# Two-layer encoder with attention and a routed mixture of experts: buffers in order of release, a shorter router, weights on GpSimd, and split last blocks

## The chip, the cores and the metric

The kernel runs on one core of a Trainium2 chip. Times are device microseconds (us). The kernel before takes 744.83 us, the median of 3 runs (744.15 to 745.65).

## The reference, cut to what matters

256 tokens of width 1024 go through two layers in float32. Attention reads three groups of columns of `h @ w_in`; the router sends each token to the two best of eight experts in the best of four groups; the 32 experts' weights are read whole.

```python
for l in range(2):
    h = rms_norm(x, attn_norm[l])
    u = split(h @ w_in[l])                       # 2080 columns
    o = concat(mla(u), windowed_gqa(u), differential(u))
    x = x + o @ w_out[l]
    t = rms_norm(x, ffn_norm[l])
    g = argmax(t @ w_rg + b_rg)                  # one group of 4
    e = top2((t @ w_re + b_re)[group g])         # two of its 8 experts
    w = softmax(top2 values) * softmax(group logits)[g]
    x = x + sum over e of w_e * (silu(t @ w_gate[e]) * (t @ w_up[e])) @ w_down[e]
return rms_norm(x, final_norm)
```

## The kernel before, in words

The program is written engine by engine in the order in which each engine runs it; semaphores join the engines, and nothing reorders the work. Float32 matmuls appear in the trace as two instructions each (x2).

**Weights.** One ring of ten buffers (`ring`, `UNIT` = 4096 columns, 2 MB each) takes every large weight through SyncE's (SP's) queue, in the order of `pass_loads`. A layer's experts are 48 units: eight rounds (i = 0 to 7) of four experts, each round four units of gate and up weights and two of down weights. The first ten units of a layer go where attention's own tiles lie. Their transfers wait on `freed_attn`, which PE (TensorE) raises four times in a layer; each later unit waits on `freed`, raised when PE has read the unit that was in its buffer. `landed` is what PE waits for in turn.

**Attention** is a loop of 24 steps (`t_`) over 20 score maps: PE makes the scores of a map (L678), DVE (VectorE) the row maxima, ACT (ScalarE) the exponentials, DVE scales them, PE transposes them (L709), ACT or DVE copies the transpose, PE multiplies it with the values (L737, and L744 for the differential heads). Between those PE runs pieces of other products: `project_in(9, ...)` (L584, by the table `FILL`) and `project(j, k)`, the output projection (L663), block j of the output and slice k of the contraction, eight slices each. After the loop come the remaining projections, the transposes of the differential heads (L756), and the transposes of the new x for the router (`turn_h`, L541).

**Router.** PE multiplies with the router's weights (`logit_ps`, L771). DVE finds the group, masks, finds two experts, and writes `member`, one column for each bin of slots. PE sums `member` over the tokens into ranks (L783 to L787); DVE turns them into `key` and then `pick`, a 0/1 matrix that puts a token in a slot; PE gathers the tokens by it (L551), DVE scales the result (L1356, `gather_out`), and the first matmul of the experts (L807, `gate_up`) follows. A bin has 32 slots for one expert (a narrow round: four experts side by side on the PE array), or 64 slots for a pair (a wide round: the matmuls run twice). A whole pass over the 48 units is repeated while any bin has more tokens than slots.

**Experts.** gate_up (L807), SiLU on ACT, product on DVE, transposes, down projection in two halves of 512 columns (L821, `project_down`), copies of each half (DVE L1409, ACT L991), and `scatter` (L834), which adds the rows back to the tokens in four PSUM banks. These banks are started from x (`start_from_x`, L571). At a layer's end the banks are copied into x; at the end of the program x is squared and summed by ACT (token tile 0) and DVE (tile 1), GpSimd (POOL) makes the reciprocal root in two instructions for each tile (L1008, L1010), DVE multiplies with it and the gain, and two transfers take the result out.

## Time and profile before

| | us |
|---|---|
| median of 3 runs | 744.83 |
| the profiled execution's own time | 743.16 |
| its span, first to last instruction | 741.4 |
| PE busy in the span | 652.0 |
| DVE / ACT / POOL busy | 203.9 / 130.8 / 34.8 |
| bytes moved | 234.57 MB |

The span holds layer 0's attention up to about 150 us, its router to 173 us, its experts to 370 us, then the same for layer 1 up to 732 us, and an end of 9 us. A row of the timeline gives the start, the duration, the engine, the line and operation, the names written and read, how many instructions were merged, and in brackets how long the engine sat idle before it and what ended that. A row of the windows gives the busy time of each engine in a stretch (with its count of instructions), the granted clock of TensorE, the busy share of the 16 DMA engines, and GB/s. The granted clock is 1.00 at 2.4 GHz and 0.50 at 1.2 GHz.

### The profile page before, as it was taken

How to read it: one execution, taken by the hardware profiler on the slowest of the kernel's cores; microseconds unless marked ns; L12 is line 12 of the kernel's file. 1: busy time of each engine (PE TensorE's matmuls, PEld its weight loads, DVE VectorE, ACT ScalarE, POOL GpSimd, SP SyncE). 2: the span in 40 equal slices, each digit the busy share in tenths (PEclk: the TensorE clock that was granted, in tenths of full speed). 3: DMA queues.
4: the chain of work that ended last, by engine and by line, in shares of the span. 5: the costliest groups of instructions: out<-in, count | busy, mean ns of one | idle time of the engine just before them, and what ended most of it. 6: DMA issues, size and time to landing. Idle time of an engine off the chain costs nothing.

```text
span 741.4 us, 9437 instructions
## 1 busy us (share of the span) xinstructions
PE 652.0 (88%) x3622; PEld 344.4 (46%) x3622; DVE 203.9 (27%) x671; ACT 130.8 (18%) x375; POOL 34.8 (5%) x79
## 2 busy tenths in 40 slices
PE   6999988979999857867799998899799999999873
PEld 4566645456444322423255665455554443444321
DVE  2042674262111110100120447733511111102113
ACT  1023573002000000000102245710110001001001
POOL 1040000000000000000001300000000000000001
PEclk9999998989999998999999999999799999999998
DMA  9930058387999999999994000945899999999992
GB/s 372 427 128 1 0 206 362 113 331 322 430 427 428 428 427 429 427 426 429 423 428 189 1 1 0 390 190 208 348 400 428 429 428 427 425 428 428 426 429 118
DMA packets 18047, 234.57 MB, mean 316 GB/s; under 512 B 2000, under 2 KB 2128, under 8 KB 2768
## 3 DMA queue, kind: packets, MB, share of 16 engines
q1 hardware_dynamic: 17856, 233.87, 75.1%
q8 instruction: 29, 0.48, 0.3%
q14 instruction: 18, 0.15, 0.1%
q10 hardware_dynamic: 144, 0.07, 0.0%
HBM read 232.89 MB, written 1.05 MB: 316 GB/s over the span
## 4 chain that ended last, share of the span: by engine, by line
PE 68%; DMA 22%; DVE 5%; issue 1%; ACT 1%; POOLq 1%; DVEq 1%; SPq 0%; ACTq 0%
DMA ring<-expert_units_dram 21%; PE banks L584 15%; PE banks L807 12%; PE banks L663 8%; PE banks L821 7%; PE banks L551 6%; PE banks L834 6%; PE banks L678 2%; PE banks L614 2%; PE banks L709 2%; PE banks L621 1%; PE banks L737 1%; PE banks L541 1%; PE banks L744 1%; PE banks L571 1%
## 5 line engine op out<-in xcount | busy, mean ns | idle before, releaser
L807 PE MATMUL banks<-ring,shared 128*32 128x512 f32 (+1 forms) x1024 | 143.2, 623 | 24.7 <-DMA ring<-expert_units_dram 24.2
L584 PE MATMUL banks<-ring 128*128 128x384 f32 (+2 forms) x320 | 115.7, 514 | 2.1 <-DVE ring L1095 2.1
L807 PEld LDWEIGHTS banks<-ring,shared 128*32 128x32 f32 (+1 forms) x1024 | 38.6, 117 | 115.7 <-issue 74.5
L821 PE MATMUL banks<-ring,shared 128*32 128x512 f32 (+1 forms) x512 | 71.3, 607 | 20.1 <-DMA ring<-expert_units_dram 12.4
L584 PEld LDWEIGHTS banks<-ring 128*128 128x128 f32 x320 | 59.6, 190 | 46.7 <-issue 23.8
L1396 DVE SCALAR_TENSOR_TENSOR shared<-shared,cc,banks 128x256 f32<-128x256 f32 x19 | 9.1, 481 | 165.6 <-ACT shared L986 165.6
L663 PE MATMUL banks<-ring,shared 128*128 128x512 f32 x96 | 47.3, 636 | 0.4 <-ACT ring L947 0.4
L821 PEld LDWEIGHTS banks<-ring,shared 128*32 128x32 f32 (+1 forms) x512 | 19.3, 115 | 60.4 <-issue 35.1
L551 PEld LDWEIGHTS banks<-shared,x 128*128 128x128 f32 x320 | 40.5, 202 | 13.1 <-issue 11.5
L986 ACT ACTIVATE shared<-banks,slot_rs 128x256 f32<-128x256 f32 x19 | 9.0, 474 | 192.2 <-PE banks L807 192.1
L1356 DVE TENSOR_TENSOR shared<-banks,cst 128x512 f32<-128x512 f32 x36 | 24.9, 692 | 62.7 <-PE banks L551 62.3
L551 PE MATMUL banks<-shared,x 128*128 128x128 f32 x320 | 41.9, 288 | 0.0
L551 PEld LDWEIGHTS banks<-ms,x 128*128 128x128 f32 x256 | 30.7, 195 | 10.4 <-issue 10.4
L834 PE MATMUL banks<-shared,ms 128*128 128x512 f32 x64 | 31.5, 614 | 3.2 <-DVE shared L1409 1.8
L551 PE MATMUL banks<-ms,x 128*128 128x128 f32 x256 | 32.3, 281 | 0.0
L834 PE MATMUL banks<-shared 128*128 128x512 f32 x64 | 30.9, 606 | 0.0
L947 ACT ACTIVATE ring<-banks,nmax 128x256 f32<-128x256 f32 x56 | 26.1, 472 | 26.6 <-DVE nmax L1186 26.1
L1095 DVE SCALAR_TENSOR_TENSOR ring<-banks,rs,cst 128x256 f32<-128x256 f32 (+4 forms) x48 | 15.9, 393 | 51.6 <-ACT ring L902 45.4
L663 PEld LDWEIGHTS banks<-ring,shared 128*128 128x128 f32 x96 | 18.6, 206 | 19.2 <-issue 18.5
L991 ACT COPY shared<-banks 128x512 f32<-128x512 f32 x16 | 9.4, 585 | 92.2 <-PE banks L821 92.2
L1008 POOL TENSOR_SCALAR rs<-ssq 128x1 f32<-128x1 f32 x10 | 3.0, 298 | 479.1 <-ACT shared L887 457.8
L1186 DVE TENSOR_REDUCE nmax<-banks 128x2 f32<-128x512 f32 x28 | 19.2, 686 | 13.9 <-PE banks L678 13.7
(187 smaller groups left out, 609.6 us busy)
## 6 DMA issues: line engine op xcount, KB each, us to landing
ring<-expert_units_dram SPq DMA_DIRECT2D x96, 2048.0 KB, 26.0
ring<-in_w_in_dram SPq DMA_DIRECT2D x16, 1040.0 KB, 25.0
ring<-in_w_out_dram SPq DMA_DIRECT2D x4, 2048.0 KB, 31.4
ring<-in_w_up_dram SPq DMA_DIRECT2D x2, 1632.0 KB, 30.0
cst<-const_dram SPq DMA_DIRECT2D x1, 1116.5 KB, 22.7
x<-in_x_dram SPq DMA_DIRECT2D x2, 512.0 KB, 4.3
out_dram<-ring SPq DMA_DIRECT2D x2, 512.0 KB, 2.7
g_fin<-in_final_norm_dram SPq DMA_DIRECT2D x1, 512.0 KB, 33.9
```

What stands on the lines that cost most here:

```text
L551: mm = pe.matmul(ps[:, bank, (k - k0) * P:(k - k0 + 1) * P], x[:, tt, k * P:(k + 1) * P], pick[n % 2][:, tt, :], start=(tt == 0), stop=(tt ...
L584: mm = pe.matmul(ps[:, bank, 0:w], hT[:, k, tt * P:(tt + 1) * P], win[:, k, c0:c0 + w], start=(k == 0), stop=(k == KD - 1))
L614: mm = pe.matmul(ps[:, bank, 0:288], lowT[:, c, tt * P:(tt + 1) * P], wq[:, c, half * 288:(half + 1) * 288], start=(c == 0), stop=(c == 2))
L663: mm = pe.matmul(ps[:, WOUT_BANKS[j], :], o_chunk(k)[:, j // 2 * P:(j // 2 + 1) * P], wout[:, k, j % 2 * 512:(j % 2 + 1) * 512], start=(k ...
L678: mm = pe.matmul(ps[:, m % 4, qt * T:(qt + 1) * T], MAPS[m][0](qt), MAPS[m][1], start=True, stop=True)
L807: mm = pe.matmul(ps[r0:r0 + w, gu_bank(l, i, j // 2), :].rearrange("p (w f) -> p w f", w=2), hTg[i % 2][:, k, r0:r0 + w], unit_gu(n)[:, k ...
L821: mm = pe.matmul(ps[r0:r0 + w, 4 + half, :], hidT[which][:, c, r0:r0 + w], unit_down(6 * i + 4 + half)[:, 2 * which + j, c, :], start=(whi ...
L834: mm = pe.matmul(ps[:, 2 * tt + half, :], pickT[i % 2][:, tt * P:(tt + 1) * P], y_sb[:, half, :], start=False, stop=False, skip_group_chec ...
L947: i = act.activation(prob[t_ % 4][:, qt, :], src, ACT.Exp, bias=nmax[:, t_, qt:qt + 1], accum_out=psum_[:, t_, qt:qt + 1])
L1095: return dve.scalar_tensor_tensor(out=out_, in0=src, scalar=rs[:, tt:tt + 1], in1=cs, op0=ALU.mult, op1=ALU.mult)
L1186: i = dve.tensor_reduce(nmax[:, t_, :], v, AX, ALU.max, negate=True)
L1356: dve.tensor_tensor(hTg[n % 2][:, k0:k0 + 4, :], ps[:, bank, :].rearrange("p (k s) -> p k s", k=4), lay(g_ffn, l)[:, k0:k0 + 4].unsqueeze( ...
```

## The change

1. The ring's buffers are taken in another order (`BUF`), and `freed_attn` is raised five times in a layer, at other places. Two buffers wait on the second (in `project(2, 2)`), one each on the third, fourth and fifth.
2. In the attention loop `FILL` runs in steps 3 to 7 and not 3 to 8; the last rotary embedding of the differential keys and its copy of values are made one step sooner; four of the slices of `project(0, k)` move from steps 14 to 17 to steps 16 to 19 (`OUT_STEPS`). After the loop two projections stand behind the transposes of the differential heads; `turn_h(l, 1, 0)` comes two projections sooner, and both tiles' logits run together.
3. The sum of squares of token tile 1 ahead of the router is made by ACT and not by DVE.
4. The router's weights are padded to 40 columns: 4 group logits, 4 with a bias of -3e38, 32 expert logits. DVE masks the 32 expert logits with -3e38 outside the group and takes the top two of 32 at once.
5. The chain for the gate weights (L1314 to L1322) goes to POOL, with a power of -1 for the reciprocal. DVE applies the weights after `routed`, and PE waits for that (`weighed`) before its first `turn_pick`.
6. Three of the four `start_from_x` stand behind the logits; the ranks are 3 matmuls and not 5.
7. Rounds of layer 1 are other sets of experts (`ROUNDS`), one of them wide and not three. From the inputs, layer 0 has at most 31 tokens on an expert; in layer 1 the pair (1, 7) has 63 and the pair (28, 30) has 51 of 64 slots, and each other expert at most 29 of 32.
8. A layer's last two units are laid out, loaded, multiplied and scattered in blocks of 256, 256, 256, 128 and 128 columns.
9. After the last layer x isn't copied out first: ACT squares the PSUM banks, DVE multiplies them with the final gain, POOL joins the halves' sums, ACT and DVE scale half of the columns each, and four transfers take the result.

```diff
-QUAD = (2, 0, 3, 1, 4, 7, 5, 6)
-WIDE = ((), (0, 1, 7))
+    ((8, 9, 10, 11), (1, 7, 28, 30), (12, 13, 14, 15), (3, 4, 5, 6), (16, 17, 18, 19), (0, 2, 29, 31), (20, 21, 22, 23), (24, 25, 26, 27)))
+WIDE = ((), (1,))
...
-BUF = [n % NBUF for n in range(NUNIT)]
+BUF = [(0, 1, 2, 3, 4, 9, 5, 6, 7, 8)[n % NBUF] for n in range(NUNIT)]
+BLOCKS = ((0, 0, 256), (0, 256, 512), (1, 0, 256), (1, 256, 384), (1, 384, 512))
+BLOCK_BANKS = (4, 5, 6, 7, 4)
...
-                        sp.wait_ge(s["freed_attn"], 4 * l + (1, 1, 1, 1, 1, 2, 3, 3, 4, 3)[BUF[n]])
+                        sp.wait_ge(s["freed_attn"], 5 * l + (1, 1, 1, 1, 1, 2, 3, 4, 5, 2)[BUF[n]])
...
-                    if j == 3 and k == 0:
+                    if (j, k) in ((2, 2), (3, 3)):
                         mm.then_inc(s["freed_attn"], 1)
...
-                FILL = {3: (0, 1), 4: (1, 2), 5: (2, 3), 6: (3, 5), 7: (5, 6), 8: (6, 8)}
+                FILL = {3: (0, 2), 4: (2, 3), 5: (3, 4), 6: (4, 6), 7: (6, 8)}
+                OUT_STEPS = (12, 13, 16, 17, 18, 19)
...
+                pe.wait_ge(s["hT_sb"], 8 * l + 5)
+                start_from_x(0, 0).then_inc(s["freed_attn"], 1)
+                turn_h(l, 1, 1)
+                logits(0)
+                logits(1)
+                start_from_x(0, 1).then_inc(s["freed_attn"], 1)
+                start_from_x(1, 0)
+                start_from_x(1, 1)
                 pe.wait_ge(s["member_ready"], l + 1)
-                pe.matmul(ps[:, 5, 0:NBIN], tri, member[:, 0, :], start=True, stop=True)
-                pe.matmul(ps[:, 5, 64:64 + NBIN], ones, member[:, 0, :], start=True, stop=False)
...
+                pe.matmul(ps[:, 5, 2 * NBIN:3 * NBIN], ones, member[:, 1, :], start=True, stop=False, skip_group_check=True)
+                pe.matmul(ps[:, 5, 0:2 * NBIN], tri, member[:, :, :], start=False, stop=False, skip_group_check=True)
+                pe.matmul(ps[:, 5, NBIN:3 * NBIN], ones, member[:, 0:1, :].broadcast_to([P, 2, NBIN]),
+                          start=False, stop=True, skip_group_check=True).then_inc(s["rank_ps"], 1)
...
+                        if i == NIT - 1:
+                            pe.wait_ge(s["hidTa_sb"], u + 1)
+                            down_block(0)
+                            down_block(1)
+                            pe.wait_ge(s["pickT_sb"], u + 1)
+                            for m in range(2, 5):
+                                scatter_block(u, m - 2)
+                                down_block(m)
+                            scatter_block(u, 3)
+                            scatter_block(u, 4)
+                            continue
...
+                rms_rows((3 * l + 2, 3 * l + 3), 0)
+                pool.wait_ge(s["rt_exp"], 2 * l + 2)
...
+                pool.tensor_scalar(wts[:, 2, :], wts[:, 1, :], 1.0, None, ALU.add)
...
+                pool.tensor_tensor(wts[:, 2, :], wts[:, 2, :], gsum[:, :], ALU.mult)
+                pool.tensor_tensor(wts[:, 3, :], wts[:, 2, :], nhalf[:, 8:10], ALU.pow)
+                pool.tensor_tensor(wts[:, 3, :], wts[:, 3, :], rs[:, :], ALU.mult)
+                pool.tensor_tensor(wts[:, 4, :], wts[:, 3, :], wts[:, 1, :], ALU.mult).then_inc(s["wts_ready"], 1)
...
+            for half in range(2):
+                act.wait_ge(s["acc1_ready" if half else "acc0_ready"], act.snap(passes) * NIT)
+                for tt in range(TT):
+                    if tt == 1:
+                        act.wait_ge(s["fin_gain"], 2 * half + 1)
+                    act.activation(junk, ps[:, 2 * tt + half, :], ACT.Square, accum_out=fssq[:, half, tt:tt + 1]).then_inc(s["fin_sq"], 1)
```

On PE, in the attention loop, this is what stands in a row in steps 14 to 18, before (L709 transposes the probabilities, L663 is the output projection, L737 and L744 multiply with the values, L678 makes scores):

```order
L709 MATMUL banks<-cst,ring 128x128 x4
L663 MATMUL banks<-ring,shared 128x512 x2
L737 MATMUL banks<-ring 64x256 x4
L678 MATMUL banks<-ring 128x256 x8
L709 MATMUL banks<-cst,ring 128x128 x4
L663 MATMUL banks<-ring,shared 128x512 x2
L744 MATMUL banks<-ring 128x64 x4
L709 MATMUL banks<-cst,ring 128x128 x4
L744 MATMUL banks<-ring 128x64 x4
```

And the same stretch on PE in the changed kernel, where L746, L698, L774, L781 and L715 are those lines in the same order:

```order
L746 MATMUL banks<-cst,ring 128x128 x4
L774 MATMUL banks<-ring 64x256 x4
L715 MATMUL banks<-ring 128x256 x8
L746 MATMUL banks<-cst,ring 128x128 x4
L698 MATMUL banks<-ring,shared 128x512 x2
L781 MATMUL banks<-ring 128x64 x4
L746 MATMUL banks<-cst,ring 128x128 x4
L698 MATMUL banks<-ring,shared 128x512 x2
L781 MATMUL banks<-ring 128x64 x4
```

Two projections left the place behind the first transposes, and two came between the transposes of step 18 and the product of step 19.

PE again, from the projections after the loop to the wait for `member`, before (L756 transposes the differential heads, L541 is `turn_h`, L771 the logits, L571 `start_from_x`):

```order
L663 MATMUL banks<-ring,shared 128x512 x10
L756 MATMUL banks<-cst,ring 128x128 x4
L663 MATMUL banks<-ring 128x512 x6
L541 MATMUL banks<-cst,x 128x128 x8
L663 MATMUL banks<-ring 128x512 x2
L771 MATMUL banks<-cst,ring 128x36 x8
L571 MATMUL banks<-x,cst 128x512 x2
L541 MATMUL banks<-cst,x 128x128 x8
L771 MATMUL banks<-cst,ring 128x36 x8
L571 MATMUL banks<-x,cst 128x512
```

And in the changed kernel (L698, L793, L576, L809 and L606 are the same five):

```order
L698 MATMUL banks<-ring,shared 128x512 x8
L793 MATMUL banks<-cst,ring 128x128 x4
L698 MATMUL banks<-ring,shared 128x512 x2
L698 MATMUL banks<-ring 128x512 x5
L576 MATMUL banks<-cst,x 128x128 x8
L698 MATMUL banks<-ring 128x512 x3
L606 MATMUL banks<-x,cst 128x512
L576 MATMUL banks<-cst,x 128x128 x8
L809 MATMUL banks<-cst,ring 128x40 x16
L606 MATMUL banks<-x,cst 128x512 x3
```

Two projections moved behind L793, the second `turn_h` stands ahead of all the logits, and three of the `start_from_x` stand right ahead of the wait for `member`.

DVE in the router, from the index of the group to the last of `member`, before:

```order
L1275 MAX_INDEX gidx<-gtop,gl 128x8 x2
L1277 CAST fidx<-gidx 128x16
L1279 TENSOR_TENSOR ohg<-cst,fidx 128x8
L1283 TENSOR_TENSOR prod<-el,ohg 128x64
L1286 TENSOR_REDUCE esel<-prod 128x16
L1289 MAX etop<-esel 128x8 x2
L1291 TENSOR_TENSOR wts<-etop 128x2
L1293 MAX_INDEX eidx<-etop,esel 128x8 x2
L1295 CAST fidx<-eidx 128x16
L1299 TENSOR_TENSOR oh<-cst,fidx 128x16 x2
L1301 TENSOR_TENSOR oh<-oh 128x16
L1305 TENSOR_TENSOR member<-oh,ohg 128x32 x2
```

Behind it stand two reductions into `member` (L1309, L1310). In the changed kernel it is this:

```order
L1401 MAX_INDEX gidx<-gtop,lgt 128x8 x2
L1403 TENSOR_TENSOR off<-cst,gidx 128x8
L1407 SCALAR_TENSOR_TENSOR sel<-off,lgt 128x32 x2
L1412 MAX etop<-sel 128x8 x2
L1415 MAX_INDEX eidx<-etop,sel 128x8 x2
L1419 TENSOR_TENSOR oh<-cst,eidx 128x64 x2
L1422 TENSOR_TENSOR member<-oh 128x2x32
```

Both casts, the reduction over groups, and the five steps after the second index that built `member` by group are gone; `member` is one sum of two 32-wide rows. In layer 1 two small maxima for the pairs follow it.

## Rows read from the trace of the kernel before

**Rows 1.** Windows of the span (columns as described above).

```profile
10.00:38.00 28.00, 28.00 (x87) 16.10 (x86) 2.19 (x8) 0.00 (x0) 0.94 (x3) 1.00 1.02 430
126.60:138.60 12.00, 12.00 (x44) 6.51 (x43) 2.73 (x6) 0.58 (x1) 1.84 (x2) 1.00 0.12 30
...
177.00:362.00 185.00, 150.90 (x1089) 67.90 (x1082) 23.83 (x64) 14.75 (x31) 0.00 (x0) 0.95 1.01 427
...
539.00:724.00 185.00, 174.90 (x1096) 80.17 (x1087) 26.52 (x76) 16.18 (x34) 0.00 (x0) 0.99 1.01 427
```

**Rows 2.** Timeline of PE in the attention loop, layer 0, then layer 1.

```profile
79.18 1.12 PE L584 MATMUL banks<-ring 128*128 128x512 f32 x2 [1.05 <-DVE ring L1095]
...
100.32 0.66 PE L633 MATMUL banks<-cst,ring 128*128 128x128 f32 x4 [1.53 <-POOL ring L1022]
...
119.03 1.97 PE L744 MATMUL banks<-ring 128*128 128x64 f32 x8 [2.06 <-ACT ring L957]
...
121.64 5.51 PE L663 MATMUL banks<-ring,shared 128*128 128x512 f32 x8
...
483.69 5.40 PE L663 MATMUL banks<-ring,shared 128*128 128x512 f32 x8 [0.45 <-ACT ring L947]
```

**Rows 3.** Two more windows, where the clock was lower.

```profile
119.00:128.00 9.00, 8.97 (x30) 5.88 (x31) 2.98 (x10) 1.60 (x5) 0.00 (x0) 0.64 0.87 368
160.00:169.50 9.50, 6.19 (x23) 5.11 (x24) 5.90 (x43) 0.41 (x3) 0.00 (x0) 0.50 1.01 432
```

**Rows 4.** Timeline of PE from the end of attention to the logits.

```profile
132.55 8.80 PE L663 MATMUL banks<-ring,shared 128*128 128x512 f32 x20
...
142.63 5.42 PE L663 MATMUL banks<-ring 128*128 128x512 f32 x12 [0.84 <-DVE ring L1247]
...
148.76 1.88 PE L663 MATMUL banks<-ring 128*128 128x512 f32 x4
...
155.37 1.97 PE L771 MATMUL banks<-cst,ring 128*128 128x36 f32 x16 [0.35 <-DVE ring L1087]
```

**Rows 5.** Timeline of DVE and PE, router of layer 0 to the first expert matmul.

```profile
158.27 0.35 DVE L1267 SCALAR_TENSOR_TENSOR gl<-banks,rs,cst 128x4 f32<-128x4 f32 x2 [1.23 <-POOL rs L1010]
...
160.34 0.23 DVE L1283 TENSOR_TENSOR prod<-el,ohg 128x64 f32<-128x64 f32 x1
...
163.31 0.65 PE L783 MATMUL banks<-member,cst 128*128 128x38 f32 x2 [5.03 <-DVE member L1310]
...
165.70 0.30 DVE L1362 SCALAR_TENSOR_TENSOR key<-banks,member 128x38 f32<-128x38 f32 x2
...
167.31 4.96 PE L551 MATMUL banks<-shared,x 128*128 128x128 f32 x32
...
173.13 7.07 PE L807 MATMUL banks<-ring,shared 128*32 128x512 f32 x64 [0.24 <-DVE shared L1356]
```

**Rows 6.** The chain that ended last (start, us, what): the gather of round 1.

```profile
180.21 3.78 PE banks L551 x32
```

**Rows 7.** GpSimd's power on two columns, all of them (groups by line, mean ns).

```profile
L1036 POOL TENSOR_TENSOR rsc<-rsc,nhalf 128x2 f32<-128x2 f32 x4 | 2.8, 700 | 0.6
```

**Rows 8.** Timeline at the end of layer 0, then at the program's end.

```profile
365.51 1.92 PE L821 MATMUL banks<-ring,shared 128*32 128x512 f32 x16
...
372.17 2.10 PE L584 MATMUL banks<-ring 128*128 128x512 f32 x5
...
727.24 1.92 PE L821 MATMUL banks<-ring,shared 128*32 128x512 f32 x16
...
729.87 1.98 PE L834 MATMUL banks<-shared,ms 128*128 128x512 f32 x4 [0.70 <-ACT shared L991]
...
734.92 1.28 DVE L1427 SCALAR_TENSOR_TENSOR ring<-x,rs,g_fin 128x1024 f32<-128x1024 f32 x1 [0.97 <-POOL rs L1010]
735.05 1.20 POOL L1008 TENSOR_SCALAR rs<-ssq 128x1 f32<-128x1 f32 x1 [0.27 <-issue]
...
736.98 1.29 DVE L1427 SCALAR_TENSOR_TENSOR ring<-x,rs,g_fin 128x1024 f32<-128x1024 f32 x1 [0.78 <-POOL rs L1010]
```

407 lines of the change are left out of this document (245 added, 162 removed).

## The prediction

> **What bounds the kernel now.** I read the windows first. From 177 to 362 us and from 539 to 724 us the 16 DMA engines are full, 427 GB/s [rows 1]. A unit is 2.097 MB, so 4.92 us; 185 us hold the 38 units that come after the ten that fill the ring. In both stretches PE waits for weights. So a layer's experts end 38 units after the moment at which PE frees its first buffer, and that is PE's first expert matmul: L807 starts at 173.13 [rows 5], frees a buffer 1.8 us later, and the transfers run at full rate from about 176.7. Ahead of that they stand still for want of a free buffer: 0.12 of the engines busy from 126.6 to 138.6 [rows 1]. That idle time is only a symptom. Ten units need 49 us, the stretch from 101 to 173 has 72, and what sets the resumption is the path of PE, DVE and ACT through attention and router. Hence the sum: each us off that path ahead of L807 is a us off the layer, each us off what follows the last unit's landing is another, and nothing inside the rounds counts. That includes two wide rounds fewer in layer 1: wide rounds or not, the second full window is as long as the first [rows 1].
>
> **The attention loop.** PE waits 1.05 us at 79.18 for the last rotary step of the keys, and 1.53 us at 100.32 for its sum on POOL [rows 2]. Both steps now come one step sooner and both waits should go. But DVE does the same work in the same stretch, and behind the first wait it is nearly full. Between nothing and 2.6 us I take 1.0 for each layer.
>
> At 119.03 PE has waited 2.06 us for ACT's copy of a transpose [rows 2]. ACT comes no sooner, but two of the moved projections (0.86 us each: 20 instructions, so 10 projections, in 8.8 us [rows 4]) now lie in that gap. They come out of steps 14 and 15, where PE waits for ACT anyway, so by themselves they gain nothing. What can go is the clock: from 119 to 128 the granted clock is 0.64 [rows 3], the lower level, 1.2 GHz, for most of it, and it fell right behind that wait. PE is busy in all of these 9.0 us, on the path: 9.0 x (1 - 0.64) = 3.2 us. In layer 1 eight instructions of L663 took 5.40 us [rows 2] instead of 8 x 0.43 = 3.44, so 1.9 us. With PE busy through the gap I expect both back: 3.2 and 1.9. The other end is zero, if the emptier steps 14 and 15 make it fall there.
>
> **The end of attention.** PE waited 0.84 us, 1.1 with its weight loads, for DVE's copy of the transposed heads ahead of 142.63 [rows 4]. Two projections, 1.7 us, now stand there: 1.1 us gained (0.8 to 1.1). From the last projection's end at 150.5 [rows 4] to the first router instruction at 158.27 [rows 5] it took 7.8 us: logits of tile 0, two `start_from_x`, `turn_h`, logits of tile 1, DVE's square and POOL's root, with the root last (its wait of 1.23 stands in the row). Now: one `start_from_x` 0.86, `turn_h` 0.9, two sets of logits of 1.75 each (1.97 with its tail [rows 4]) and 0.15 to DVE: 5.4. The square on ACT starts when x is mixed, under `turn_h`, and ACT and POOL need some 2.4 us: hidden under 3.5 us of logits. Gain 2.4; if tile 1's square were late instead, 1.0 less.
>
> **The router.** DVE took from 158.27 to 163.25, just ahead of 163.31 [rows 5], for `member`: 5.0 us of small steps at 0.25 to 0.45 from start to start. I count the new ones: two affine ops of 40 columns 0.40, maxima 0.32, indices 0.44, mask 0.24, two masked sums 0.42, maxima 0.33, indices 0.46, two one-hots of 64 columns 0.46 (0.23 for a 64-column op [rows 5]), sum 0.25. Together 3.3, so 1.7 less; layer 1 has two more small ones, 0.4.
>
> PE's five rank matmuls start at 163.31 and DVE's `key` at 165.70: 2.4 us at half clock [rows 3, 5]. PE had then been idle 5.03 us. Three `start_from_x`, 2.6 us, now fill the wait, which is 3.3 long, so PE stands only 0.7 us and I expect the clock to stay at 2.4 GHz. Three rank matmuls then take 0.85 instead of 2.4: 1.5 less. From `key` to the gather it was 1.6 us, with the fourth `start_from_x` in between; without it 1.0: 0.6 less. The gather took 4.96 us at half clock [rows 5], 3.78 at full [rows 6]: 1.2 less. Sum for the router 1.7 + 1.5 + 0.6 + 1.2 = 5.0 us in layer 0.
>
> Added waits: PE waits for `weighed` behind the gather, DVE for POOL's five steps ahead of copying the gather. After `member` come ACT's exponentials, 1.2 us, then POOL: a power on two columns 0.70 [rows 7], four small ops of 0.2 and gaps of 0.14, so 2.1. DVE gets the weights 3.3 us after `member` and needs 1.0 in layer 0, 2.0 in layer 1 with its eight small copies. PE ends the gather at 0.1 + 0.85 + 1.0 + 3.8 = 5.7. Layer 0 hides it all; in layer 1 DVE is at 5.3 and has one copy of 0.7 to do before the gather's end, 0.3 late. So layer 1: 5.0 - 0.4 - 0.3 = 4.3. Bounds for the router: 2.2 (clock low throughout) to 5.5.
>
> One row speaks against POOL: at 735.05 its short op took 1.20 us, while DVE ran from 734.92 to 736.20 [rows 8]. If each of five POOL ops met such a DVE op, the chain would grow by 5 us, of which 2.4 are hidden in layer 0 and less in layer 1; in this stretch DVE's ops are 0.2 to 0.5 us, so I take nothing.
> The Trainium skill (SBUF — State Buffer, section "SBUF: two separate sides") says that DVE and GpSimd share a port pair under an exclusive lock, held for a whole instruction, and that a DVE op with two SBUF inputs takes it too. By that rule, the row at 735.05 agrees, and any DVE op of the router can stand in POOL's way, though only for its own 0.2 to 0.5 us.
>
> **The tails.** Layer 0: last landing 365.51, first matmul of layer 1 at 372.17 [rows 8], 6.66 us: down projection 1.92, copy 0.7, scatter 1.98, copy, transposes. With the last block 128 columns wide the down projection takes 0.65, the copy 0.3, the scatter 0.5, but the scatter of the block of 256 before it, 0.85, gets in the way: the scatter ends 1.9 after landing instead of 4.6, 2.7 gained. Layer 1: landing 727.24, end of the execution at 743.16 with a span to 741.4. Same 2.7. Then copy of x 0.6, square 1.3, POOL twice, DVE twice to 738.27 [rows 8]: 6.4 us. Now from the banks: ACT's square 0.8, second 0.8 beside DVE's gain, POOL's second pair 1.4 (it meets DVE once), scaling 0.6 on two engines: 3.7. Gain 2.7, so 5.4. If the clock is low at either tail, each gives back 1.2.
>
> **The sum.** Layer 0: 1.0 + 3.2 + 1.1 + 2.4 + 5.0 = 12.7. Layer 1: 1.0 + 1.9 + 1.1 + 2.4 + 4.3 = 10.7. Tails 2.7 + 5.4 = 8.1. Together 31.5: from the profiled execution's 743.16 to 711.7. The median stands 1.7 above that execution: 713.4.
>
> **Rivals.**
> A. The clock falls all the same: PE is emptier in steps 14 and 15, and its short waits in the router suffice. For it: it fell in both layers behind gaps of 2 us; against it: it did not behind the 1.53 at 100.32 [rows 2]. Cost: 3.2 + 1.9, and rank and gather at half clock, 2 x 1.9: 8.9 us, time 722. Only the first pair: 718.5.
> B. POOL or the late `weighed` becomes the bound before L807: up to 2.6 in layer 0 and 4 in layer 1, time 720.
> C. The small blocks don't stream. Three transfers more in each layer, and nothing in the trace is below 1 MB in a stream of weights; those of 1.06 MB ran at 430 GB/s [rows 1], like the units. Bound: 1.6 us (from L807's first release to the full rate) for each, 9.6, time 723. The Trainium skill (DMA: Bandwidth & Descriptors, section "Anatomy of one DMA — SWDGE (gpsimd) path") fits about 2.0 us fixed to each transfer; paid in a row it would be an estimated 12 us here. No run here shows it for 0.5 MB, and the 430 GB/s of the 1.06 MB ones speak against paying it in a row.
> D. The other side: a second pass in layer 1. The pair (1, 7) fills 63 of 64 slots. From 65 on, 48 more units, 236 us: about 950. The count is worked out from the inputs, so rounding would have to move two tokens.
> E. The loop gives its full 2.6 and nothing is lost: 709.
>
> **How the numbers follow.** Forecast 0.55, A 0.19, B 0.08, C 0.07, E 0.08, D 0.02, and 0.01 that it stays within 0.2% (1.5 us, what a measurement of this kernel can tell) because the transfers take up all of it. Faster by over 0.2%: 0.97; within: 0.01; slower: 0.02. The time is the forecast's, 713.4. The range, 707 to 723, runs from E's edge to A and C.
>
> **What would show it.** L807 of layer 0 at about 160.5 and not 173.1; full transfers from about 164; the idle DMA stretch behind the first five units less than half of 12 us; no granted clock under 0.9 in the 9 us behind the loop's step 19; the gather 3.8 us long in both layers; DVE's router 3.3 us; from the last landing to the next layer 4.0, to the end 8.7. Wrong would be: a gather at half clock, L807 waiting for DVE's weights, a granted clock near 0.5 in steps 14 to 19, a full window longer than 187 us, or a second pass.

## The result and the profile after

The changed kernel takes 725.65 us, the median of 4 runs (723.8 to 727.57), and the kernel before in the same rounds 745.24 us: a ratio of 0.974, with a 95% interval of 0.971 to 0.976. In later rounds it took 723.32 us (721.2 to 723.89) against 746.26, a ratio of 0.969 (0.967 to 0.972). So it is faster, by 20 to 23 us. The forecast was 31.5 us and 713.4 us, and both results lie outside its range of 707 to 723. The direction was right and the size was not.

By stage, in the two profiled executions (spans 741.4 and 723.1 us, so 18.3 us to account for; the times are read off PE's timeline):

| stage | before | after | gained | forecast |
|---|---|---|---|---|
| L0: start of the layer to first scores | 65.0 | 66.1 | -1.1 | 0 |
| L0: first scores to the end of the last projection | 76.1 | 73.0 | 3.1 | 5.3 |
| L0: from there to gate_up | 22.5 | 15.3 | 7.2 | 7.4 |
| L0: gate_up to the last gate/up unit | 182.6 | 184.1 | -1.5 | 0 |
| L0: from there to layer 1's first projection | 16.4 | 15.1 | 1.4 | 2.7 |
| L1: first scores to the end of the last projection | 75.4 | 73.3 | 2.1 | 4.0 |
| L1: from there to gate_up | 22.4 | 15.9 | 6.6 | 6.7 |
| L1: gate_up to the last gate/up unit | 182.5 | 183.5 | -1.0 | 0 |
| L1: from there to the end of the scatters | 14.4 | 14.7 | -0.3 | 2.7 |
| L1: end of the scatters to the end of the span | 9.5 | 7.6 | 1.9 | 2.7 |

The router came as forecast. The loop and the ends of the layers did not. The first row is no effect of the change: this stage took between 65.0 and 66.1 us in layer 0 of every kernel run here, the kernel before included, without any pattern, and 65.0 in layer 1 of all.

These are rows of the windows of the changed kernel, with the columns of [rows 1]: the loop's first steps, DVE's full stretch, the place where the clock was low before the change, the full stretch of the transfers, layer 1's router, and layer 1's last gate/up unit.

```profile
94.60:104.20 9.60, 5.89 (x44) 3.64 (x41) 8.98 (x41) 6.75 (x26) 0.73 (x1) 0.98 0.42 148
102.00:108.00 6.00, 4.88 (x30) 3.09 (x31) 3.58 (x16) 3.79 (x15) 0.00 (x0) 0.72 1.00 423
119.00:128.00 9.00, 8.20 (x37) 4.79 (x36) 4.72 (x16) 3.43 (x11) 0.00 (x0) 1.00 0.74 313
167.00:350.00 183.00, 149.91 (x1065) 66.34 (x1058) 22.68 (x62) 13.92 (x29) 0.00 (x0) 0.94 1.00 425
505.00:511.00 6.00, 6.00 (x24) 3.44 (x23) 3.17 (x24) 0.52 (x4) 0.00 (x0) 0.72 0.93 347
700.00:705.00 5.00, 4.22 (x22) 1.59 (x23) 0.23 (x1) 0.47 (x1) 0.00 (x0) 0.66 1.00 418
```

The granted clock at 119 to 128 us is 1.00 now, where [rows 3] had 0.64. But it is 0.72 at 102 to 108 us, where it had been full, and it is low again in layer 1's router and at layer 1's last gate/up unit. The transfers still run at 425 GB/s.

PE's timeline of the changed kernel, in the loop and at the end of layer 0, and the first two rows of the end of layer 1:

```profile
99.00 0.60 PE L668 MATMUL banks<-cst,ring 128*128 128x128 f32 x4
101.06 0.63 PE L746 MATMUL banks<-cst,ring 128*128 128x128 f32 x4 [1.46 <-ACT ring L1041]
102.93 1.11 PE L774 MATMUL banks<-ring 128*64 128x256 f32 x8 [1.24 <-ACT ring L1041]
104.23 2.09 PE L715 MATMUL banks<-ring 32*128 32x256 f32 x16 [0.18 <-ACT ring L1031]
...
348.02 1.92 PE L846 MATMUL banks<-ring,shared 128*32 128x512 f32 x16 [1.48 <-DMA ring<-expert_units_dram]
349.88 2.05 PE L586 MATMUL banks<-shared,x 128*128 128x128 f32 x16
...
352.71 1.93 PE L881 MATMUL banks<-ring,shared 128*32 128x256 f32 x32 [0.56 <-DVE shared L1482]
354.57 1.13 PE L899 MATMUL banks<-shared,ms 128*128 128x256 f32 x4
355.63 1.07 PE L881 MATMUL banks<-ring,shared 128*32 128x256 f32 x16
...
359.90 1.17 PE L899 MATMUL banks<-shared,ms 128*128 128x128 f32 x8
361.01 2.26 PE L576 MATMUL banks<-cst,x 128*128 128x128 f32 x16
...
700.78 3.29 PE L846 MATMUL banks<-ring,shared 128*32 128x512 f32 x16 [3.45 <-DMA ring<-expert_units_dram]
704.00 2.33 PE L586 MATMUL banks<-shared,x 128*128 128x128 f32 x16
```

The loop's two old waits are gone: none stands ahead of L668 at 99.00, where [rows 2] had 1.53 us. But two waits for ACT's copies stand right behind it, of 1.46 and 1.24 us, and L715 at 104.23 runs at half clock (2.09 us; 1.15 at full). The second of them is not new. The kernel before had it in the same place, after its wait of 1.53 us:

```profile
102.47 1.08 PE L737 MATMUL banks<-ring 128*64 128x256 f32 x8 [1.05 <-ACT ring L957]
```

So PE stands still as long as before at this place, 2.7 us where it was 2.6. At the end of layer 0 PE waits for the last gate/up unit at 348.02 and then for no transfer any more. It has 13 us of work of its own up to 361.07. Part of it is L586, the gather for a further pass that never comes.

### The profile page after: what moved, and what is told of

It reads as the page before. It is cut to its first block, busy times and chain, and to the rows that moved or that the text cites. A ratio compares the mean times of both kernels' runs of the same rounds, so it can differ in the third digit from the quotient of the medians.

```text
span 723.1 us, 9661 instructions
## 1 busy us (share of the span) xinstructions
PE 632.2 (87%) x3730; PEld 337.5 (47%) x3730; DVE 195.0 (27%) x639; ACT 134.8 (19%) x387; POOL 37.4 (5%) x91
## 3 DMA queue, kind: packets, MB, share of 16 engines
HBM read 232.92 MB, written 1.05 MB: 324 GB/s over the span
## 4 chain that ended last, share of the span: by engine, by line
PE 62%; DMA 30%; DVE 4%; ACT 2%; issue 1%; DVEq 1%; POOLq 0%; POOL 0%; SPq 0%; ACTq 0%
DMA ring<-expert_units_dram 29%; PE banks L619 16%; PE banks L846 9%; PE banks L698 7%; PE banks L586 6%; PE banks L860 4%; PE banks L910 4%; PE banks L715 3%; PE banks L649 2%; PE banks L746 1%; PE banks L656 1%; PE banks L576 1%; PE banks L881 1%; PE banks L774 1%; PE banks L899 1%
## 5 line engine op out<-in xcount | busy, mean ns | idle before, releaser
L846 PE MATMUL banks<-ring,shared 128*32 128x512 f32 (+1 forms) x1024 | 134.9, 641 | 37.6 <-DMA ring<-expert_units_dram 37.0
L846 PEld LDWEIGHTS banks<-ring,shared 128*32 128x32 f32 (+1 forms) x1024 | 33.3, 115 | 123.9 <-issue 63.4
L860 PE MATMUL banks<-ring,shared 128*32 128x512 f32 (+1 forms) x448 | 57.0, 607 | 23.7 <-DMA ring<-expert_units_dram 16.1
L586 PEld LDWEIGHTS banks<-shared,x 128*128 128x128 f32 x320 | 38.4, 194 | 14.4 <-issue 12.2
L698 PE MATMUL banks<-ring,shared 128*128 128x512 f32 x96 | 44.2, 596 | 0.9 <-ACT ring L1031 0.9
L586 PE MATMUL banks<-shared,x 128*128 128x128 f32 x320 | 40.3, 281 | 2.0 <-DVE shared L1461 2.0
L860 PEld LDWEIGHTS banks<-ring,shared 128*32 128x32 f32 (+1 forms) x448 | 14.7, 112 | 55.8 <-issue 26.2
L586 PEld LDWEIGHTS banks<-ms,x 128*128 128x128 f32 x256 | 31.2, 198 | 10.9 <-issue 10.9
L586 PE MATMUL banks<-ms,x 128*128 128x128 f32 x256 | 32.8, 284 | 0.0
L910 PE MATMUL banks<-shared 128*128 128x512 f32 x64 | 31.5, 615 | 0.0
L698 PEld LDWEIGHTS banks<-ring,shared 128*128 128x128 f32 x96 | 17.1, 192 | 16.7 <-issue 15.3
L1315 DVE TENSOR_REDUCE nmax<-banks 128x2 f32<-128x512 f32 x28 | 19.2, 685 | 15.9 <-PE banks L715 15.7
L1083 ACT COPY shared<-banks 128x512 f32<-128x512 f32 (+1 forms) x16 | 8.7, 546 | 78.8 <-PE banks L860 76.1
L910 PE MATMUL banks<-shared,ms 128*128 128x512 f32 x48 | 23.2, 606 | 0.0
L746 PE MATMUL banks<-cst,ring 128*128 128x128 f32 x128 | 20.4, 283 | 3.0 <-ACT ring L1041 2.9
```

Source lines behind the costliest of these rows:

```text
L586: mm = pe.matmul(ps[:, bank, (k - k0) * P:(k - k0 + 1) * P], x[:, tt, k * P:(k + 1) * P], pick[n % 2][:, tt, :], start=(tt == 0), stop=(tt ...
L698: mm = pe.matmul(ps[:, WOUT_BANKS[j], :], o_chunk(k)[:, j // 2 * P:(j // 2 + 1) * P], wout[:, k, j % 2 * 512:(j % 2 + 1) * 512], start=(k ...
L746: t = pe.transpose(ps[:, 4 + n_ % 2, kt * T + qt * P:kt * T + (qt + 1) * P], prob[unit_buf(n_)][:, qt, kt * P:(kt + 1) * P], ident)
L846: mm = pe.matmul(ps[r0:r0 + w, gu_bank(l, i, j // 2), :].rearrange("p (w f) -> p w f", w=2), hTg[i % 2][:, k, r0:r0 + w], unit_gu(n)[:, k ...
L860: mm = pe.matmul(ps[r0:r0 + w, 4 + half, :], hidT[which][:, c, r0:r0 + w], unit_down(6 * i + 4 + half)[:, 2 * which + j, c, :], start=(whi ...
L910: mm = pe.matmul(ps[:, 2 * tt + half, :], pickT[i % 2][:, tt * P:(tt + 1) * P], y_sb[:, half, :], start=False, stop=False, skip_group_chec ...
```

## Experiments

All times are medians; the ratio is to the kernel before in the same rounds. The changed kernel's own ratio was 0.974 in one set of rounds and 0.969 in another, 725.65 and 723.32 us. So a difference of 2 or 3 us between medians of different rounds proves little, and the readings below rest on the timelines wherever they can. Each timeline is that of one execution.

### Ends of the layers

**no_next_gather.** The gather of the last round goes; a further pass makes it at its start.

```diff
+                    with pe.If(pe.snap(again) > 0):
+                        for part in range(2):
+                            gather(done * NIT + l, 0, part)
...
-                        gather(q + 1, i + 1, 1).then_inc(s["freed"], 1)
+                        if i < NIT - 1:
+                            gather(q + 1, i + 1, 1).then_inc(s["freed"], 1)
```

> The changed kernel without the gather that a layer's last round makes for a further pass (L586, 2.05 us on PE, and DVE's copy of it, 0.69); a further pass, if there is one, now makes it at its start. Theory 1: behind the landing of the last gate/up unit PE works in a row, and only ACT's SiLU, DVE's product and the transposes stand beside the gather. Taking it away lets the down projection start 0.8 us sooner in each layer (352.71 becomes 351.9), so 1.6 us in all: 724.0 us. Theory 2: the gather and its copy are on the path in full, 2.7 us for each layer: 720.2 us. Theory 3: the last transfer's landing is the bound and PE's row is chance: 725.6 us, with PE waiting for a DMA ahead of the last blocks.

722.28 us, ratio 0.969 (0.966 to 0.973). PE's timeline at the end of layer 1:

```profile
700.27 1.92 PE L851 MATMUL banks<-ring,shared 128*32 128x512 f32 x16 [1.49 <-DMA ring<-expert_units_dram]
703.43 0.44 PE L940 MATMUL banks<-cst,shared 128*128 128x128 f32 x2 [1.24 <-DVE shared L1538]
704.33 1.98 PE L886 MATMUL banks<-ring,shared 128*32 128x256 f32 x32 [0.46 <-ACT shared L1086]
...
707.73 1.07 PE L886 MATMUL banks<-ring,shared 128*32 128x256 f32 x16 [0.36 <-DMA ring<-expert_units_dram]
```

The down projection starts 4.06 us behind the last gate/up unit's start instead of 4.69, so 0.6 gained. Then a transfer is waited for, for 0.36. From the last gate/up unit's start to the end of the scatters it took 12.90 us, and 13.05 in the changed kernel's layer 0, so only 0.15 of the 0.6 reached the end. The gather mostly covered SiLU, product and transposes, as theory 1 has it, and behind it the transfers come close, as theory 3 has it. Theory 2 is out. The median is lower than theory 1's 724.0, but its interval is 5 us wide and takes in the changed kernel's 723.32. In this execution the clock also stayed full in layer 1's loop.

**whole_halves.** The last two units as whole halves again.

> The changed kernel with a layer's last two units loaded, multiplied and scattered as whole halves of 512 columns again. Theory 1: PE's row of work behind the last gate/up unit is the bound, so the blocks gained nothing: from gate_up to the next layer's first projection 199.0 to 199.5 us in layer 0 (199.3 now), and 725 to 727 us in all. Theory 2: the blocks gained their 2.7 us in each layer, and something else in the change made the stream of weights as much longer: 202.0 us from gate_up to the next layer and 731 us in all.

```diff
-                    if n < NUNIT - 2:
-                        unit_load(l, n)
-                    for m, block in enumerate(BLOCKS):
-                        if block[0] == n - (NUNIT - 2):
-                            block_load(l, m)
+                    unit_load(l, n)
```

725.13 us, ratio 0.974 (0.970 to 0.977): not to be told from the changed kernel. But the last gate/up unit ran at half clock in both layers here (3.23 and 3.02 us, not 1.92) and in one layer of the changed kernel, so this run alone doesn't price the blocks. It had to be done again with the clock held (clock_whole, below).

**clock_whole** is that run on top of clock_fill (below), the same edit. 

> The kernel clock_fill with a layer's last two units as whole halves. With the clock held at the last gate/up units, its low level no longer blurs the comparison. Theory 1: the blocks are worth 1.4 us in each layer (15.1 us from the last gate/up unit to the next layer against 16.45 in the kernel before, both at full clock): 722.5 us. Theory 2 (the prediction's term): 2.7 us in each layer: 725.1 us. Theory 3: they are worth nothing: 719.7 us.

721.19 us, ratio 0.967 (0.964 to 0.970), 1.5 us above clock_fill, with intervals that overlap. Layer 0, with the clock full throughout:

```profile
345.71 1.92 PE L858 MATMUL banks<-ring,shared 128*32 128x512 f32 x16 [1.06 <-DMA ring<-expert_units_dram]
...
350.60 1.92 PE L872 MATMUL banks<-ring,shared 128*32 128x512 f32 x16 [1.28 <-DMA ring<-expert_units_dram]
353.43 1.95 PE L922 MATMUL banks<-shared,ms 128*128 128x512 f32 x4 [0.91 <-DVE shared L1548]
...
362.15 4.14 PE L618 MATMUL banks<-ring 128*128 128x512 f32 x12
```

From the last gate/up unit to the next layer 16.44 us; clock_fill has 14.96. In layer 0 the blocks are worth 1.5 us, as theory 1 has it, and not 2.7. In layer 1 the clock was low at the first half, so that end doesn't compare.

### The attention loop

**loop_before.** FILL, the rotary step, ACT's values and OUT_STEPS as before; the rest of the change stays.

```diff
-                FILL = {3: (0, 2), 4: (2, 3), 5: (3, 4), 6: (4, 6), 7: (6, 8)}
-                OUT_STEPS = (12, 13, 16, 17, 18, 19)
+                FILL = {3: (0, 1), 4: (1, 2), 5: (2, 3), 6: (3, 5), 7: (5, 6), 8: (6, 8)}
+                OUT_STEPS = (12, 13, 14, 15, 16, 17)
```

> The changed kernel with the attention loop's pieces of other products where they were before: project_in(9) in steps 3 to 8, ACT's values and the last rotary step one step later, project(0, k) in steps 12 to 17. Theory 1: ACT bounds steps 5 to 19, the moved pieces only moved PE's waits. The loop up to step 20 stays within 0.5 us of now; the granted clock is full at 102 to 108 us and falls at 119 to 128 us, as before the change. The low clock costs 3.2 and 1.9 us there and cost 1.4 and 1.7 at 102 to 108: 2 us slower, 727.6 us. Theory 2 (the prediction's sum): 1.0 in each layer, 3.2 and 1.9 us are all given back: 732.8 us. Theory 3: no difference in any stretch, 725.6 us.

728.77 us, ratio 0.977 (0.973 to 0.981): 3.1 above the changed kernel's 725.65, nearest to theory 1. From the first to the last scores it took 38.7 and 40.0 us, though, where the changed kernel has 37.9 and 38.1 and theory 1 allowed 0.5.

```profile
103.46 1.97 PE L774 MATMUL banks<-ring 128*64 128x256 f32 x8 [1.05 <-ACT ring L1040]
...
121.25 1.10 PE L781 MATMUL banks<-ring 128*128 128x64 f32 x8 [2.06 <-ACT ring L1040]
...
123.25 5.40 PE L698 MATMUL banks<-ring,shared 128*128 128x512 f32 x8 [0.45 <-ACT ring L1030]
```

The gap of 2.06 us and the low clock behind it are back, so the moved projections did remove that one. But the clock was low at 103.46 as well, and at the same place in layer 1, which theory 1 denied. The kernel before had the same waits in the same steps and no fall there in its profiled execution. Behind these waits the clock falls in some executions and not in others, so a fall at this place is not shown to be the change's doing.

**rope_early** (on top of clock_fill) takes the last rotary step out of DVE's full stretch. In the changed kernel DVE is busy 8.98 of 9.60 us there, first window above, and its rotary step of 1.00 stands in the middle.

```diff
-                FILL = {3: (0, 2), 4: (2, 3), 5: (3, 4), 6: (4, 6), 7: (6, 8)}
+                FILL = {2: (0, 2), 3: (2, 4), 4: (4, 6), 5: (6, 8)}
...
-                    if t_ in (0, 8):
+                    if t_ in (0, 6):
```

> The kernel clock_fill (without the last gather, with the multiplies in PE's waits), and in it the last project_in(9) in steps 2 to 5 and the last rotary step (L1224, 1.00 us on DVE at 97.0 us of the changed kernel) in step 6 and not 8. Theory 1: DVE bounds steps 8 to 12; from 94.6 to 104.2 us it has no idle time over 0.2 us, so its 1.00 us there comes off the path when it moves to where DVE waits 1.1 us for PE: from the first to the last scores 35.8 us and not 36.8 in each layer, 717.7 us in all. Theory 2: ACT or PE bounds these steps: 719.7 us. Theory 3: the projection stands in the way of earlier steps and the loop gets longer: over 720.5 us.

722.14 us, ratio 0.968 (0.965 to 0.972): 2.4 above clock_fill, and the first to the last scores took 39.6 us (some 1.6 of it low clock) and 38.1 us. Theory 3. PE, and then DVE:

```profile
79.78 1.88 PE L625 MATMUL banks<-ring 128*128 128x512 f32 x4
...
96.84 0.63 PE L755 MATMUL banks<-cst,ring 128*128 128x128 f32 x4 [1.89 <-ACT ring L1066]
...
90.43 0.42 DVE L1333 CUSTOM_DVE_ANT_0 ms<-banks,cst 128x256 f32<-128x256 f32 x1 [2.45 <-PE banks L721]
```

PE had no idle time in steps 2 to 5, so its pieces pushed the scores back, and DVE then waited 2.45 us for them. The early steps are bound by PE, the later ones by DVE. A piece of work moved from the one to the other is paid for at once. The change's own move by one step is of that kind, on a smaller scale. In layer 0 the clock also fell in this loop, though the multiplies of loop_fill (below) are in it: it fell behind the wait of 1.89 us at 96.84, ahead of all of them.

### The clock

**loop_fill** puts seven multiplies that nobody reads into PE's gaps in the loop.

```diff
+                    if t_ == 11:
+                        pe.wait_ge(s["nmax_ready"], NMAPS * l + 10)
+                        spin(0, 256, 3)
...
+                    if t_ in (11, 15):
+                        spin(0, 256, 2)
```

> The changed kernel with seven multiplies of 256 columns that nobody reads (0.43 us each) on PE: three and two ahead of its two waits for ACT's copies at 99.6 to 102.9 us, two ahead of the one at 111.1 us. Theory 1: the granted clock falls in the loop because PE stands still there; with the gaps filled it stays at 1.00 up to the end of attention, and the 1.55 us lost to it in each layer come back: 3.1 us, 722.6 us. Theory 2: the clock falls whatever PE does in the gaps: 725.7 us, the low stretch stays at 102 to 107 us. Theory 3: the multiplies make PE late for the copies and cost up to 1 us in each layer: 726 to 728 us.

723.04 us, ratio 0.969 (0.966 to 0.973). PE and the windows:

```profile
99.07 1.46 PE L607 MATMUL banks<-x,cst 128*128 128x256 f32 x6
100.69 0.63 PE L754 MATMUL banks<-cst,ring 128*128 128x128 f32 x4 [0.17 <-ACT ring L1052]
...
102.57 1.08 PE L785 MATMUL banks<-ring 128*64 128x256 f32 x8 [0.38 <-ACT ring L1052]
103.87 1.15 PE L720 MATMUL banks<-ring 32*128 32x256 f32 x16 [0.22 <-ACT ring L1042]
```

The scores that took 2.09 us take 1.15, and from the first scores to the end of the last projection it is 71.97 us in both layers, against 73.0 and 73.3. So the fall costs 1.1 and 1.3 us there. The median alone wouldn't show it, since the changed kernel gave 723.32 in its later rounds. Theory 1 holds in its mechanism: the gaps let the clock fall. In the seven kernels with the changed loop as it is, it fell there in 12 of 14 layers; with the same loop and the multiplies (this kernel and five more) in none of 12.

The Trainium skill (TensorE: Matmul & The Clock Gate, section "A second HAM failure mode: psum-queue depth-cycling") tells of a kernel whose short, frequent idle stretches between groups of matmuls make the clock swing between its two levels. The traces agree: it fell to the lower level behind waits of 1.46 and 1.24 us, and no longer when they were filled.

**clock_fill** adds multiplies ahead of `member` and of the last two gate/up units, and leaves out the last gather.

```diff
+                            if i == NIT - 1 and k in (4, 6):
+                                spin(5, 512, 2)
...
+                spin(6, 256, 2)
                 pe.wait_ge(s["member_ready"], l + 1)
```

> The changed kernel without the last round's gather for a further pass, with the seven multiplies in the loop, two more of 256 columns ahead of the wait for member, and two of 512 columns (0.86 us each) ahead of the waits for each of a layer's last two gate/up units. Theory 1: each of these waits lets the clock fall in a part of the executions, and the multiplies prevent it: 2.3 us from the loop, 1.3 from the router of one layer, 1.3 from the last gate/up unit of one layer (3.29 us at half clock in layer 1, 1.92 in layer 0), 1.2 from the gather: 6.1 us, 719.5 us. Theory 2: only the gather's 1.2 us come: 724.4 us. Theory 3: the multiplies ahead of the last units delay them, since the unit had landed: 2 us slower than theory 2.

719.69 us, ratio 0.964 (0.962 to 0.967). That is theory 1's number, but partly by luck: in layer 1's router the clock fell all the same (the gather took 5.46 us), the gather left out brings little (no_next_gather), and the number was counted from 725.65 and not from 723.32. The end of layer 1:

```profile
697.56 1.92 PE L865 MATMUL banks<-ring,shared 128*32 128x512 f32 x16 [1.06 <-DMA ring<-expert_units_dram]
...
705.02 1.07 PE L900 MATMUL banks<-ring,shared 128*32 128x256 f32 x16 [0.35 <-DMA ring<-expert_units_dram]
...
707.76 0.64 PE L900 MATMUL banks<-ring,shared 128*32 128x128 f32 x16 [0.61 <-DMA ring<-expert_units_dram]
```

The last gate/up unit was at half clock, in whole or in part, in 12 of 18 layers of the nine profiles with the change in which PE simply waits for it (the changed kernel's two among them), and in none of 12 layers of the six with the multiplies there. In the kernel before, which waits in the same way, it was at full clock in both layers. PE now waits for the transfers again, so the landing bounds this end once more. It is also later: 13.6 us from the last gate/up unit to the end of the scatters, where no_next_gather's layer 1 took 12.90 and the kernel before 14.4. So at this end the blocks, with the gather left out, bring 0.8 us where the multiplies stand and 1.5 where they don't. What delays the last blocks isn't shown.

**sfx_early** tests how the router lost its clock before the change: two `start_from_x` stand between the logits.

```diff
                 logits(0)
-                logits(1)
-                start_from_x(0, 1).then_inc(s["freed_attn"], 1)
+                pe.wait_ge(s["hT_sb"], 8 * l + 8)
+                start_from_x(0, 1)
                 start_from_x(1, 0)
-                start_from_x(1, 1)
+                logits(1)
+                start_from_x(1, 1).then_inc(s["freed_attn"], 1)
```

> The changed kernel with two of the three start_from_x between the two tiles' logits and one behind them. Theory 1: DVE's router starts 1.7 us later in each layer, PE is idle some 2.5 us ahead of the ranks and its clock falls: ranks at half clock 0.8 longer and the gather about 1.2 longer, in layer 0; half of that in layer 1. 1.7 x 2 + 2.0 + 1.0 = 6.4, so 732 us. Theory 2: the clock doesn't fall for 2.5 us of idle time: 3.4 us slower, 729 us. Theory 3: ACT's squares and POOL's root bound the start of DVE's router, and the clock stays: 725.6 us.

730.23 us, ratio 0.980 (0.976 to 0.984), 4.6 above the changed kernel's 725.65 and between theories 1 and 2. The trace is on theory 1's side. The ranks and the gather of layer 0:

```profile
158.22 0.41 PE L825 MATMUL banks<-member,cst 128*128 128x34 f32 x2 [2.55 <-DVE member L1423]
...
160.09 5.29 PE L586 MATMUL banks<-shared,x 128*128 128x128 f32 x32 [0.99 <-DVE shared L1462]
```

PE stood still for 2.55 us, the ranks were still at full clock, and then the gather is 1.45 us longer than 3.84, in layer 1 even 6.75 us long.

**wide_logits** and **clock_fill2** look for what lets the clock fall in layer 1's router still, where clock_fill's gather took 5.46 us. The first multiplies with 128 columns in place of 40 (`cst[:, O_WR + (l * KD + k) * NR:... + P]`), the second adds `spin(6, 256, 2)` behind the ranks and one more multiply ahead of `member` in layer 1.

> The kernel clock_fill with the router's logits multiplied by 128 columns of the constants in place of 40 (the 88 more are read by nobody). Theory 1: the clock falls at the router because of the 32 multiplies of 40 columns (3.66 us), though PE doesn't wait in them: with 128 columns the granted clock stays at 1.00 until gate_up in both layers, which gives back 1.6 us where it fell (one layer of clock_fill's two), while the logits take 0.45 us longer in each: 719.0 us. Theory 2: the gap ahead of the ranks, 0.3 us, lets it fall: the low stretch stays, and 0.9 us are added: 720.6 us.

> The kernel clock_fill with two more multiplies of 256 columns (0.86 us) between the ranks and the gather, where PE waits 0.99 us for pick, and in layer 1 a third one ahead of its wait for member (0.29 us). Theory 1: these last gaps let the clock fall in layer 1's router of clock_fill, clock_weights and wide_logits; with them filled the gather takes 3.84 us in both layers and not 5.46 in layer 1: 1.6 us less than clock_fill, 718.1 us. Theory 2: layer 1's router loses the clock for another reason: the gather stays at 5.4 us in layer 1, 719.7 us.

wide_logits: 719.76 us, ratio 0.965 (0.962 to 0.968). The 32 multiplies took 3.74 us and not 3.66, 0.08 more, not 0.45. The low stretch stays in layer 1, so it doesn't need the narrow multiplies:

```profile
506.85 0.41 PE L837 MATMUL banks<-member,cst 128*128 128x34 f32 x2 [0.36 <-DVE member L1452]
...
508.72 5.47 PE L586 MATMUL banks<-shared,x 128*128 128x128 f32 x32 [0.99 <-DVE shared L1487]
```

clock_fill2: 718.69 us (717.86 to 720.48), ratio 0.964 (0.961 to 0.966), the best of all, though not to be told from clock_fill. The gather is 3.84 us long in both layers, as theory 1 has it, but the low stretch didn't go. It came earlier, under the last logits and `start_from_x`, which took 4.32 us:

```profile
499.00:502.00 3.00, 3.00 (x30) 3.00 (x28) 0.95 (x2) 0.24 (x2) 0.75 (x2) 1.00 0.97 317
502.00:505.00 3.00, 3.00 (x9) 1.73 (x8) 1.79 (x13) 0.00 (x0) 0.00 (x0) 0.53 0.85 360
```

PE had been busy in every us of the windows there. So neither theory holds in full, and what lets the clock fall at this place stays open.

**changed_again**, the changed kernel beside clock_fill2. 

> The changed kernel itself, beside clock_fill2 on one chip. Its runs so far: 725.65 us (723.8 to 727.6). Both theories: 725.7 us, and the difference to clock_fill2 is 7.5 us by theory 1, 6.0 by theory 2.

723.32 us: the whole of what the clock and the last gather cost is 4.6 us, less than both theories' 6.0 and 7.5, since the changed kernel itself came out 2.3 us lower than in its first rounds.

### Parts forecast at nothing

**ring_before** takes the buffers in rising order (`BUF = [n % NBUF for n in range(NUNIT)]`). 

> The changed kernel with the ring's buffers taken in rising order again, with the new places of freed_attn. Theory 1: the transfers' idle stretch in attention is only a symptom, ten units are in long before they are needed: 725.6 us, gate_up at the same time after a layer's start (154.2 us) and the same 183.1 us from there to the last gate/up unit. Theory 2: the new order is what lets the stream take off in time, so without it a unit (4.9 us) is missing behind gate_up in each layer: 735 us.

727.08 us, ratio 0.976 (0.973 to 0.978). gate_up came at 154.5 and 154.1 us after the layer's start (changed kernel 154.4 and 154.2), and theory 2's missing unit isn't there. To the last gate/up unit it was 184.8 us in layer 0 and 183.5 in layer 1, where most other kernels had 183.0 to 183.2. The changed kernel's first profile shows a like lengthening in layer 0 (184.1), so I don't put it down to the order. But the median is 1.4 us above the changed kernel's first and 3.8 above its second, and the second's interval of the ratio (0.967 to 0.972) lies below this one's. The order may be worth a few us; whether it is, and by what, stays open.

**three_wide** has layer 1's eight sets in a row, three of them wide. 

> The changed kernel with layer 1's rounds as before: eight sets of four experts in a row, three of them wide. Theory 1: inside the rounds the transfers are the bound, so PE's extra work in two more wide rounds costs nothing; DVE has eight small copies less behind the router, which gains at most 0.3 us: 725.4 us. Theory 2: the last wide round delays PE so far that a buffer is freed late, and layer 1's stream is 1 to 2 us longer: 727 us.

724.73 us, ratio 0.972 (0.969 to 0.975). To layer 1's last gate/up unit 183.7 us, against 183.5: nothing, theory 1.

**clock_weights** has the five steps for the weights on DVE, on top of clock_fill. 

> The kernel clock_fill with the five small steps for the gate weights on DVE (its reciprocal in place of POOL's power), behind routed. Theory 1: in layer 0 the gather hides them; in layer 1, with eight small copies more, DVE's first copy of the gather comes 0.7 us late: 720.4 us. Theory 2: DVE has room in both layers: 719.7 us. Theory 3: DVE is late in both layers, 1 us in each: 721.7 us.

720.75 us, ratio 0.967 (0.964 to 0.970). A layer's start to gate_up took 152.5 and 154.2 us, clock_fill's 152.7 and 154.2: theory 2. Weights on POOL neither gain nor cost, as far as this can tell (the median is 1.1 above clock_fill's 719.69, whose runs reach 720.58).

## Why the prediction missed

Of the 13.2 us that are missing (31.5 forecast, 18.3 between the profiles), 5.2 lie at the ends of the layers, 4.1 in the loop, 2.5 in the stream of weights, 1.1 in layer 0's first stage and 0.3 in the routers.

**What held.** The sum's frame held in the main: the transfers stay full at 425 GB/s, and a us off the path ahead of gate_up is a us off the layer. The stage from the last projection to gate_up gave 7.2 and 6.6 us, forecast 7.4 and 6.7. Rows of the timeline of all engines in layer 0, changed kernel:

```profile
153.88 0.43 DVE L1394 SCALAR_TENSOR_TENSOR lgt<-banks,rs,cst 128x40 f32<-128x40 f32 x2 [2.65 <-PE banks L809]
...
157.33 0.41 PE L824 MATMUL banks<-member,cst 128*128 128x34 f32 x2 [0.84 <-DVE member L1422]
...
159.20 3.84 PE L586 MATMUL banks<-shared,x 128*128 128x128 f32 x32 [0.99 <-DVE shared L1461]
...
160.58 0.36 DVE L1435 TENSOR_TENSOR oh<-oh,wts 128x64 f32<-128x64 f32 x2 [0.55 <-POOL wts L1190]
...
163.90 2.35 PE L846 MATMUL banks<-ring,shared 128*32 128x512 f32 x20 [0.24 <-DVE shared L1482]
```

`member` took DVE 3.4 us (forecast 3.3), PE stood 0.84 ahead of the ranks (0.7), the gather took 3.84, and the router 10.0 us where [rows 5] give 14.9. In layer 1 it took 10.6: the clock was low under `start_from_x` (505 to 511 us, 0.72), most of it where PE would have waited for `member`. POOL's five steps took 2.2 us (158.34 to 160.55), forecast 2.1, so the growth by 5 us that was weighed and taken at nothing didn't come. DVE waited 0.55 us for POOL's weights at 160.58 and was still in time for the gather, so rival B is out. C's 1.6 us for each small transfer didn't come either: the longest waits for blocks were 0.36 us in no_next_gather and 0.35 and 0.61 in clock_fill. D and E are out by the time. Rival A is what came, in other places. One sign missed without a price: the transfers' idle stretch behind the first five units was to be less than half of 12 us and is still about 8 (0.80 of the engines busy from 123 to 126 us, then 0.01, 0.00 and 0.38 in the next three stretches of 3 us).

**The tails: 2.7 and 5.4 forecast, 1.4 and 1.6 found.** The step that failed is "the scatter ends 1.9 after landing instead of 4.6". It priced only what follows the last block, as if PE stood idle when that lands. The warning was in the row: L821 at 365.51 has no idle time ahead of it [rows 8]. PE came straight from the first half's scatter and had no slack in front of the last landing. With the blocks it works without a pause from 352.71, a scatter of 256 columns takes 1.06 us from start to start and not 0.85, and the last one ends 8.4 us later. At 4.92 us for a unit the last block lands an estimated 9.84 us behind the last gate/up unit's start, and the scatters end 13.05 behind it: 3.2 us after the landing and not 1.9. In layer 0 at full clock the blocks are worth 1.5 us (clock_whole). "If the clock is low at either tail, each gives back 1.2" was written down and given no chance; L846 took 3.29 us and not 1.92 at 700.78. The final part's mechanism was right and its size off, 1.9 and not 2.7:

```profile
717.05 0.60 ACT L1099 ACTIVATE shared<-banks 128x512 f32<-128x512 f32 x1
...
718.13 0.72 ACT L1104 ACTIVATE ring<-x,rs 128x512 f32<-128x512 f32 x1 [0.39 <-POOL rs L1199]
```

ACT's four squares ended 2.3 us behind the scatters, where 1.6 was forecast, and the scaling took 0.72 for each tile and not 0.6. From the last scaling to the end of the span, with the transfers out, it took 3.4 us and not 3.1.

**The clock in the loop: 3.2 and 1.9 forecast.** The low clock of [rows 3] sat behind the gap ahead of L744, two projections filled that gap, and the clock is 1.00 there now: the mechanism was right. Its size was not. These rows go from that L744 to the next one, before in layer 0 (which begins at 119.03 in [rows 2]) and layer 1, and in the changed kernel's layer 0:

```profile
127.00 1.00 PE L744 MATMUL banks<-ring 128*128 128x64 f32 x8
...
481.69 1.10 PE L744 MATMUL banks<-ring 128*128 128x64 f32 x8 [2.06 <-ACT ring L957]
...
488.92 1.00 PE L744 MATMUL banks<-ring 128*128 128x64 f32 x8
...
120.54 1.10 PE L781 MATMUL banks<-ring 128*128 128x64 f32 x8 [0.35 <-ACT ring L1041]
...
126.07 1.00 PE L781 MATMUL banks<-ring 128*128 128x64 f32 x8
```

It took 7.97 and 7.23 us, and 5.53 at full clock, so the low clock had cost 2.4 and 1.7 us and not 3.2 and 1.9. "PE is busy in all of these 9.0 us, on the path" was wrong by 0.8: at full clock PE waits 0.45 us for ACT ahead of L663, as [rows 2] show for layer 1, and a slower PE in part only fills such waits. The step that failed besides is "with PE busy through the gap I expect both back", which took that gap as the only one. Behind the gaps of 1.46 and 1.24 us at 99.6 to 102.9 the clock falls now and costs 1.1 and 1.3 us (73.0 and 73.3 us against 71.95 where it stayed full). Net 1.4 and 0.4 came. Rival A looked for the fall in steps 14 to 19; it came behind step 11.

**The waits in the loop: 1.0 in each layer.** The wait of 1.05 us at 79.18 is gone. That of 1.53 us at 100.32 gave way to one of 1.46 for ACT, which waited for DVE. With the clock held it is 36.8 us from the first to the last scores, and it was 37.5, so 0.6 is what the waits gave. The prediction had noted that DVE is nearly full behind the first wait, and took 1.0 all the same. What is left of the loop stage's gain (3.1 and 2.1, less 1.4 and 0.4 for the clock, less 0.6 for the waits) is 1.1 in each layer, as forecast for the transposed heads, for which PE no longer waits.

**The stream, forecast unchanged.** From gate_up to the last gate/up unit it took 1.5 and 1.0 us longer. In most kernels here it is 183.0 to 183.2 us, before it was 182.5, so some 0.6 in each layer is lasting. The rate isn't what changed: over the first 168 us behind gate_up it was 419 and 418 GB/s before and 418 in both layers after. No run explains the longer stage, nor the first profile's 184.1, in which PE waited 4.37 us for the unit before the last (2.98 in the kernel before).
